# Delta-rule inverses in a hybrid decoder step: a level-by-level merge on TensorE against 32x32 blocks solved on VectorE and joined on TensorE

## Chip, cores and metric

One Trainium2 chip, all 8 cores. The metric is the device time of the slowest core in microseconds (us), as the median of three runs. The trace is of one profiled execution, on its slowest core.

## What is computed

One inference step of a two-layer decoder. Layer 0 has differential attention (4 heads) and a gated DeltaNet (4 heads of width 128) side by side; layer 1 has a convolution module; each layer ends in a SwiGLU block. The change touches the DeltaNet alone. For every head and every chunk of tokens it computes

```python
decay = jnp.where(incl, jnp.exp(jnp.where(incl, diff, 0.0)), 0.0)
L = jnp.where(strict, jnp.einsum('...id,...jd->...ij', k_beta, k) * decay, 0.0)
t_inv = lax.linalg.triangular_solve(eye + L, ..., left_side=True, lower=True, unit_diagonal=True)
u = t_inv @ v_beta
w = t_inv @ (k_beta * jnp.exp(g)[..., None])
...
def step(S, xs):
    v_new = u_c - w_c @ S
    o = q_c @ S + attn_c @ v_new
    S = S * jnp.exp(gl)[..., None, None] + jnp.einsum('bhck,bhcv->bhkv', k_c, v_new)
```

The kernel uses chunks of 128 tokens (the rule is exact for any chunk length), so it inverts 8 chunks x 4 heads = 32 unit triangular matrices of 128x128, and then walks through the 8 chunks with a state S of 128x128 for each head.

## The kernel before

Every core computes all 1,024 tokens of keys and values (shifted so that its own 128 tokens come last) and its own rows of everything else. `plan()` (from L153) writes out one list of steps, `STEPS`; every engine runs through the same list in order and does its own part of each step. A step that is a job of TensorE writes one of 8 PSUM banks in turn (job number modulo 8). TensorE starts a job when the bank's earlier job is evicted (`evicted`), the others wait for `job_full`. So the order in `plan()` is the order of every engine's queue.

The stages: input projections (to 294 us, three matmuls for each product), then the delta stage with the prompt attention laid between its jobs (294 to 510 us), then the output projection `wo`, the SwiGLU block `gu`/`dn`, the convolution module `pw1`/`pc`/`pw2`, and the second SwiGLU block.

The jobs of the delta stage, each over the 4 heads of a chunk c:

- `R` (L675, evicted at L1350): log-decays. VectorE subtracts and masks, four instructions, ScalarE takes the exponent (L1003) into `low_a`. For the last two chunks more columns are made for the outputs (`attn_at`, `q_dec`).
- `kk` (L678, L1369): key products, multiplied by beta and decay: the mask matrix, in `low_a`.
- `ginit` (GpSimd, L1645) and `x` at level 0: the inverse `inv` starts as the identity with its first off-diagonal.
- levels 1 to 6 (L682 to L707): `x` = `low_a` times `inv`, `t` = `inv` transposed, both evicted by ScalarE (L1011, L1016), then `p` = their product, of which VectorE copies the blocks that this level adds, under a mask (`copy_predicated`, L1388). Level 6 touches 64x64 quarters only (L1390). Two chunks go side by side; `low_a` and `inv` have four buffers.
- the scan: `vt`, `kt` (transposes of values and keys, ScalarE), `ks` (keys times state, VectorE L1398), `vn` (inverse times values, ScalarE L1035), `sa` (state update, VectorE L1407). A `ks` waits for the last `sa`.
- outputs: `kq`, `o` for the last two chunks; `sgk`, `sgv` for the sample token.

The attention's steps are `sc` (scores, VectorE L1427 and L1429), `mx` (maximum, L1438), `ex` (exponent, ScalarE L1051), `ca` and `cb` (weighting of the two maps, L1447 to L1451), `at` (transposes), `av` (values). The second number of `sc` is the map, the first the head or, for 4, the halo tokens of all heads. `qconv`, `l2q`, `qn` prepare the DeltaNet's queries. `ha`, `hb` sum squares, `an`, `gn` scale and gate, `woa` is the half of `wo` that needs attention only. `fill` holds these steps, `fill_at` the levels behind which they go.

The weights are streamed by SyncE in the order of `LOADS` into 8 slots: `w_out` in two parts, then those of the SwiGLU block, each load waiting for the job that used the slot last (L491 to L512).

## Time and profile before

| | us |
|---|---|
| median of 3 runs | 889.55 (887.65 to 890.71) |
| profiled execution, its own time | 888.43 |
| its span on the slowest core | 886.3 (cores: 880.8 to 886.3) |
| TensorE matmul busy | 822.6 (93%) |
| VectorE busy | 372.8 (42%) |
| ScalarE busy | 273.3 (31%) |
| GpSimd busy | 137.6 (16%) |
| mean granted TensorE clock | 0.971 of 2.4 GHz |

PE is TensorE, DVE is VectorE, ACT is ScalarE, POOL is GpSimd. A matmul of this kernel in f32 shows as two records; a transpose as one. The profiled execution is 1.1 us below the median of the runs. Matmul records overlap, so that a busy share of nearly one says that the queue never ran dry, not that the array is full; the distance from one start to the next tells what a record costs.

### The profile page before, as it was taken

The numbers are of one execution on the slowest core, as the hardware profiler recorded it, in microseconds if no ns is written. First come the engines' busy times: TensorE is split into PE (matmuls) and PEld (weight loads), VectorE is DVE, ScalarE is ACT, GpSimd is POOL, SyncE is SP. The second block draws the span as 40 slices with busy tenths as digits, with TensorE's granted clock in tenths as the row PEclk, the third lists the DMA queues.
The fourth block names the chain that finished last, engine by engine and source line by source line (L and its number), as shares of the span: only waits on it lengthen the run. The fifth ranks groups of instructions, "written<-read, shape, count | busy, mean of one in ns | idle before, by whom it ended". The sixth has DMA issues, their size and how long they took to land. (4 is left out here: it accounts for less than half of the span.)

```text
span 886.3 us, 14714 instructions; the slowest of 8 cores (880.8 to 886.3 us)
## 1 busy us (share of the span) xinstructions
PE 822.6 (93%) x6172; PEld 784.5 (89%) x6172; DVE 372.8 (42%) x844; ACT 273.3 (31%) x584; POOL 137.6 (16%) x158
## 2 busy tenths in 40 slices
PE   2579999999999999998999999999999788999995
PEld 1359999999999878888899999999999787999995
DVE  0392440667442686666643432222015983222101
ACT  2441122146643347545454321000001043200001
POOL 1143341132424100000000004400000820000000
PEclk9888999999999999999999999999999999999998
DMA  6960614232121500000202399954899700775501
GB/s 136 211 207 25 184 49 144 81 131 75 52 81 41 190 1 1 1 1 1 96 1 45 125 294 335 357 196 138 289 333 310 272 8 19 288 280 209 204 1 24
DMA packets 20000, 120.45 MB, mean 136 GB/s; under 512 B 3116, under 2 KB 9008, under 8 KB 13536
## 3 DMA queue, kind: packets, MB, share of 16 engines
q1 hardware_dynamic: 18256, 107.98, 37.2%
q0 software_dynamic: 1680, 11.54, 3.8%
q8 instruction: 49, 0.80, 0.4%
q14 instruction: 15, 0.12, 0.0%
HBM read 117.76 MB, written 2.67 MB: 136 GB/s over the span
## 5 line engine op out<-in xcount | busy, mean ns | idle before, releaser
L545 PE MATMUL bank<-xn_room,big 128*128 128x160 f32 (+1 forms) x912 | 118.2, 288 | 0.0
L545 PEld LDWEIGHTS bank<-xn_room,big 128*128 128x128 f32 x912 | 115.3, 191 | 0.0
L1606 POOL TENSOR_TENSOR wl<-ring,wh 128x1040 fp32r<-128x1040 f32 x28 | 73.1, 2623 | 156.8 <-ACT wh L870 156.7
L578 PE MATMUL bank<-gdn_room 128*128 128x128 f32 (+1 forms) x704 | 87.0, 273 | 4.0 <-DVE gdn_room L1388 3.9
L578 PEld LDWEIGHTS bank<-gdn_room 128*128 128x128 f32 (+1 forms) x704 | 80.4, 188 | 8.9 <-issue 8.2
L567 PE MATMUL bank<-xh,wh 128*128 128x384 f32 (+3 forms) x384 | 68.8, 323 | 6.0 <-ACT wh L870 6.0
L567 PE MATMUL bank<-xl,wh 128*128 128x384 f32 (+3 forms) x384 | 65.8, 314 | 5.6 <-DVE xl L1146 5.6
L567 PEld LDWEIGHTS bank<-xh,wh 128*128 128x128 f32 x384 | 60.1, 196 | 10.4 <-ACT wh L870 6.1
L567 PE MATMUL bank<-xh,wl 128*128 128x384 f32 (+3 forms) x384 | 66.0, 315 | 1.1 <-POOL wl L1606 1.1
L1518 DVE TENSOR_TENSOR xn_room<-bank,xn_room 128x160 f32<-128x160 f32 (+1 forms) x44 | 13.6, 309 | 124.2 <-PE bank L545 112.8
L567 PEld LDWEIGHTS bank<-xl,wh 128*128 128x128 f32 x384 | 59.7, 195 | 6.0 <-DVE xl L1146 6.0
L567 PEld LDWEIGHTS bank<-xh,wl 128*128 128x128 f32 x384 | 60.1, 195 | 1.6 <-POOL wl L1606 1.6
L1099 ACT ACTIVATE xn_room<-xn_room 128x160 f32<-128x160 f32 (+1 forms) x44 | 14.3, 325 | 145.5 <-DVE xn_room L1518 145.5
L545 PE MATMUL bank<-xn_room,gdn_room 128*128 128x160 f32 (+1 forms) x384 | 49.6, 291 | 0.0
L545 PEld LDWEIGHTS bank<-xn_room,gdn_room 128*128 128x128 f32 x384 | 49.3, 191 | 0.0
L1011 ACT ACTIVATE gdn_room<-bank 128x512 f32<-128x512 f32 (+1 forms) x48 | 26.9, 561 | 61.2 <-PE bank L578 61.0
L807 PE MATMUL bank<-xn_room,big 128*128 128x160 f32 (+1 forms) x352 | 44.0, 287 | 0.0
L1086 ACT ACTIVATE xn_room<-xn_room 128x160 f32<-128x160 f32 (+1 forms) x32 | 10.4, 324 | 108.5 <-DVE xn_room L1498 95.7
L807 PEld LDWEIGHTS bank<-xn_room,big 128*128 128x128 f32 x352 | 43.7, 191 | 0.0
L1498 DVE TENSOR_TENSOR xn_room<-xn_room,bank 128x160 f32<-128x160 f32 (+1 forms) x24 | 7.5, 310 | 84.4 <-PE bank L807 76.6
L545 PE MATMUL bank<-xn_room,ring 128*128 128x160 f32 (+1 forms) x320 | 40.9, 289 | 0.0
L545 PEld LDWEIGHTS bank<-xn_room,ring 128*128 128x128 f32 x320 | 40.6, 191 | 0.0
(355 smaller groups left out, 1336.4 us busy)
## 6 DMA issues: line engine op xcount, KB each, us to landing
big<-in_w_gu SPq DMA_DIRECT2D x14, 2048.0 KB, 9.6
ring<-in_w_in SPq DMA_DIRECT2D x28, 520.0 KB, 4.1
big<-in_w_dn SPq DMA_DIRECT2D x8, 1408.0 KB, 6.0
gdn_room<-in_w_gu SPq DMA_DIRECT2D x4, 2048.0 KB, 15.7
...
```

Source lines behind the costliest of these rows:

```text
L545: mm = pe.matmul(out[0][:, u * E:u * E + E - c0], w[:, 2 * (j % 2) + u, k, :], xf[:, k, c0:E], start=(k == 0), stop=(k == KD - 1))
L567: mm = pe.matmul(out, lhs(w, v, k), rhs(w, v, k), start=(n == 0 and k == 0), stop=(n == 2 and k == KD - 1))
L578: mm = pe.matmul(out(b4(*job), h), lhs(h), rhs(h), start=True, stop=True)
L807: mm = pe.matmul(b[:, 0:E - c0], w[:, j, :], hid[:, j, c0:E], start=(j == 0), stop=(j == KF - 1))
L1011: act.activation(prod[c % 2][0:n, :, 0:n], b4(*st)[0:n, :, 0:n], ACT.Copy).then_inc(ev(*st), 1)
L1086: act.activation(xsq[:, n, c0:E], x[:, n, c0:E], ACT.Square).then_inc(n_squared, 1)
L1099: act.activation(g, g, ACT.Silu).then_inc(gate_done, 1)
L1498: dve.tensor_tensor(d, d, b_of(*st)[:, 0:E - c0], ALU.add).then_inc(ev(*st), 1)
L1518: dve.tensor_tensor(g, b[:, 0:E - c0], r, ALU.mult).then_inc(gate_scaled, 1)
L1606: pool.tensor_tensor(wl[:, s, :], w_raw[:, s, :], wh[:, s, :].bitcast(F32), ALU.subtract).then_inc(wl_done, 1)
```

## The change

The levels go. All eight `R` and `kk` are made first, into eight buffers `low_a` and `inv`. The 128 diagonal blocks of 32x32 (8 chunks, 4 heads, 4 blocks) are brought by four VectorE transposes into a layout with one block in every partition, `blk_l` (`tin`), and all are inverted at once, column by column, in 31 pairs of instructions (`solve`). Six transposes bring the result back, four into `inv` and two more, `blk_m`, in the orientation that TensorE needs (`tout`). Then TensorE joins 32 to 64 (`x5`, `p5`, four jobs each of 16 products of 32x32) and 64 to 128 (`x6`, `t6`, `p6`, one of each for two chunks). The scan follows as one sequence over all eight chunks. Attention steps stand between the pieces of `solve` and between the scan's jobs. The decay columns of the last chunk's output are made later, in a job `Rq` of their own. The mask table `merge`, its load and its cast go. The scan's buffers `k_dec`, `v_beta`, `v_new` move into slot 1 of the weights, so only `w_out` part 0 is loaded at the start of the stage (`EARLY_LOADS` 1), and the slots are used in another order.

```diff
-    for p in range(NB // 2):
-        c, d = 2 * p, 2 * p + 1
...
+    for c in range(NB):
+        s += [("R", c), ("kk", c)]
+    s += [("binit",), ("tin",)]
+    beside = [scores(0, 0), [("mx", 0, 0)] + scores(0, 1), [("ex", 0, 0), ("mx", 0, 1), ("qconv", 0)], scores(1, 0) + [("ex", 0, 1)],
+              [("mx", 1, 0), ("ca", 0)] + scores(1, 1), [("ex", 1, 0), ("cb", 0), ("mx", 1, 1)], across(0) + [("ex", 1, 1), ("qconv", 1)],
+              [("ca", 1), ("qconv", 2)], [("qconv", 3)], [("qconv", H)]]
+    cuts = [round(n * (BLK - 1) / len(beside)) for n in range(len(beside) + 1)]
+    for n, jobs in enumerate(beside):
+        s += [("solve", cuts[n], cuts[n + 1])] + jobs
+    s += [("tout",)]
+    s += [("x5", g, u) for g in range(2) for u in range(2)] + scores(2, 0) + [("cb", 1)]
+    s += [("p5", g, u) for g in range(2) for u in range(2)] + [("l2q", 0), ("l2q", 1), ("mx", 2, 0), ("x6", 0), ("t6", 0)]
+    s += turned(0) + [("x6", 1), ("t6", 1), ("p6", 0), ("qn",)] + turned(1) + [("p6", 1)]
+    fill = {(0, 0): (across(1) + scores(2, 1), [("ex", 2, 0), ("mx", 2, 1)]), (0, 1): ([("x6", 2), ("t6", 2)], [("ex", 2, 1), ("ca", 2)]),
...
+    for c in range(NB):
+        for n, job in enumerate(("ks", "vn", "sa")):
+            jobs, then = fill.get((c, n), ([], []))
+            s += [(job, c)] + jobs + then
+    s += [("state_out",), ("woa", 2), ("woa", 3), ("hb", 0), ("hb", 1), ("gn",)]
...
-EARLY_LOADS = 2
+EARLY_LOADS = 1
-SLOT = [n % 2 if n < EARLY_LOADS else (2, 3, 4, 5, 6, 7, 0, 1)[(n - EARLY_LOADS) % 8] for n in range(len(LOADS))]
+SLOT = [0 if n < EARLY_LOADS else (2, 3, 5, 4, 1, 6, 7, 0)[(n - EARLY_LOADS) % 8] for n in range(len(LOADS))]
...
+                elif kind == "x5":
+                    g, u = args
+                    pe.wait_ge(solved, 6)
+                    lo, hi = slice(64 * u, 64 * u + BLK), slice(64 * u + BLK, 64 * (u + 1))
+                    for n in range(16):
+                        m = 16 * g + n
+                        mm = pe.matmul(b[lo, BLK * n:BLK * (n + 1)], low_all[hi, m, lo], inv_all[hi, m, hi], start=True, stop=True)
+                elif kind == "p5":
+                    g, u = args
+                    wait_evicted(pe, "x5", g, u)
+                    lo = slice(64 * u, 64 * u + BLK)
+                    for n in range(16):
+                        mm = pe.matmul(b[lo, BLK * n:BLK * (n + 1)], blk_m[lo, 16 * g + n, :], prod5[g][lo, n, :], start=True, stop=True)
...
-                elif kind == "p":
-                    c, lv = args
-                    wait_full(dve, *st)
-                    if lv < LEVELS - 1:
-                        dve.copy_predicated(inv[c % 4], merge[:, lv, :].unsqueeze(1).to_broadcast([P, H, P]), b4(*st)).then_inc(ev(*st), 1)
...
+                elif kind == "tin":
+                    for c in range(NB):
+                        wait_evicted(dve, "kk", c)
+                    for q in range(P // BLK):
+                        r = slice(BLK * q, BLK * (q + 1))
+                        step.lagged(dve.transpose(blk_l[r], low_all[r, :, r].rearrange("p n m -> p m n")))
+                    step.settle()
+                    dve.wait_ge(blk_ones, 1)
+                elif kind == "solve":
+                    for j in range(*args):
+                        shape = [P, j + 1, BLK - 1 - j]
+                        t, v = blk_tmp[:, 0:j + 1, j + 1:BLK], blk_v[:, 0:j + 1, j + 1:BLK]
+                        step(dve.tensor_tensor(t, blk_l[:, j, j + 1:BLK].unsqueeze(1).to_broadcast(shape),
+                                               blk_v[:, 0:j + 1, j:j + 1].to_broadcast(shape), ALU.mult))
+                        step(dve.tensor_tensor(v, v, t, ALU.add))
+                elif kind == "tout":
+                    dve.wait_ge(inv_zeroed, 1)
+                    for q in range(P // BLK):
+                        r = slice(BLK * q, BLK * (q + 1))
+                        dve.transpose(inv_all[r, :, r].rearrange("p n m -> p m n"), blk_v[r].rearrange("p a i -> p i a")).then_inc(solved, 1)
+                    for q in (0, 2):
+                        r = slice(BLK * q, BLK * (q + 1))
+                        dve.transpose(blk_m[r].rearrange("p n a -> p a n"), blk_v[r]).then_inc(solved, 1)
```

`step` makes VectorE wait for the instruction before. `x6` and `p6` are written like `x5` and `p5`, with eight products of 64x64, and `t6` transposes the eight upper quarters.

How this moves VectorE's queue, at the start of the stage. Before (`merge` is the mask table, `xn_room` and `side` hold the score maps, `gdn_room` masks and inverses):

```order
L1319 SCALAR_TENSOR_TENSOR big<-side,gcw,big 128x1024
L1359 SCALAR_TENSOR_TENSOR gdn_room<-bank,cum,low 128x128 x8
L1376 SCALAR_TENSOR_TENSOR gdn_room<-bank,nbeta,gdn_room 128x128 x8
L1383 COPY_PREDICATED gdn_room<-merge,bank 128x512 x2
L1427 SCALAR_TENSOR_TENSOR xn_room<-bank,side 128x512
L1427 SCALAR_TENSOR_TENSOR xn_room<-bank,side 128x256
L1429 SCALAR_TENSOR_TENSOR xn_room<-bank,side 128x256
L1388 COPY_PREDICATED gdn_room<-merge,bank 128x512 x2
L1438 TENSOR_REDUCE soft<-xn_room 128x1
```

Now, some way into `solve` (its two lines are L1419 and L1421; `ring` holds the blocks):

```order
L1421 TENSOR_TENSOR ring<-ring 128x2x30
L1419 TENSOR_TENSOR ring<-ring 128x3x29
L1421 TENSOR_TENSOR ring<-ring 128x3x29
L1475 SCALAR_TENSOR_TENSOR xn_room<-bank,side 128x512
L1475 SCALAR_TENSOR_TENSOR xn_room<-bank,side 128x256
L1477 SCALAR_TENSOR_TENSOR xn_room<-bank,side 128x256
L1419 TENSOR_TENSOR ring<-ring 128x4x28
L1421 TENSOR_TENSOR ring<-ring 128x4x28
L1419 TENSOR_TENSOR ring<-ring 128x5x27
```

Between the first and the second kind of attention work there were masked copies that wait for TensorE; now there are small dependent instructions that wait for nothing but each other.

TensorE's queue in the middle of the stage. Before, levels of two chunks with the attention between (L578 are products over heads, L701 the transposes `t`, L757 `at`, L748 `sc`):

```order
L578 MATMUL bank<-gdn_room,xn_room 128x128 x4
L701 MATMUL bank<-ident,gdn_room 128x128 x4
L578 MATMUL bank<-gdn_room,xn_room 128x128 x4
L701 MATMUL bank<-ident,gdn_room 128x128 x4
L578 MATMUL bank<-gdn_room 128x128 x4
L757 MATMUL bank<-ident,side 128x128 x8
L748 MATMUL bank<-big,head_room 128x512 x2
L578 MATMUL bank<-triu,decay 128x128 x4
L578 MATMUL bank<-gdn_room 128x128 x8
```

Now, from the last scores of the solve's part to the second `x6` (L762 `sc`, L771 `at`, L698 `x5`, L704 `p5`, L681 `l2q`, L711 `x6`, L715 `t6`, L728 `vt` and `kt`):

```order
L762 MATMUL bank<-big,head_room 128x512 x8
L771 MATMUL bank<-ident,xn_room 128x128 x8
L698 MATMUL bank<-gdn_room 32x32 x64
L762 MATMUL bank<-big,head_room 128x512 x2
L704 MATMUL bank<-ring,xn_room 32x32 x64
L681 MATMUL bank<-side,ones 128x320
L681 MATMUL bank<-side,ones 128x324
L711 MATMUL bank<-gdn_room 64x64 x8
L715 MATMUL bank<-ident,gdn_room 64x64 x8
L728 MATMUL bank<-ident,big 128x128 x8
L711 MATMUL bank<-gdn_room 64x64 x8
L715 MATMUL bank<-ident,gdn_room 64x64 x8
```

The level products are gone from it; the 64 products of `x5` stand behind the whole solve.

VectorE's queue in the scan, in chunks 1 and 2 (L1446 evicts `ks`, L1455 `sa`, L1495 to L1497 are `ca`, L1499 `cb`, L1438 `p6`, L1486 `mx`):

```order
L1486 TENSOR_REDUCE soft<-side 128x1
L1455 SCALAR_TENSOR_TENSOR state<-state,cum_exp,bank 128x128 x4
L1495 RECIPROCAL soft<-soft 128x2
L1496 TENSOR_SCALAR soft<-soft,lam 128x1
L1497 TENSOR_SCALAR side<-side,soft 128x1024
L1446 SCALAR_TENSOR_TENSOR ring<-bank,nbeta_exp,ring 128x128 x4
L1475 SCALAR_TENSOR_TENSOR xn_room<-bank,side 128x512
L1475 SCALAR_TENSOR_TENSOR xn_room<-bank,side 128x192
L1477 SCALAR_TENSOR_TENSOR xn_room<-bank,side 128x192
L1499 SCALAR_TENSOR_TENSOR side<-side,soft 128x1024
L1486 TENSOR_REDUCE soft<-xn_room 128x1
L1438 COPY gdn_room<-bank 64x8x64
```

The evictions that the next scan job waits for stand in one queue with the attention's maxima and weightings.

## Rows read from the trace of the kernel before

**Rows 1.** Windows: us, busy PE, PEld, DVE, ACT, POOL (instructions), clock, DMA share, GB/s.

```profile
294.47:509.90 215.43, 206.19 (x1658) 183.71 (x1657) 124.46 (x305) 108.91 (x248) 8.09 (x15) 0.98 0.15 48
```

**Rows 2.** Groups by form, 294 to 515 us: count, busy us, mean ns, idle before.

```profile
L578 PE MATMUL bank<-gdn_room 128*128 128x128 f32 x608 | 79.9, 281 | 3.7 <-DVE gdn_room L1388 3.6
...
L701 PE MATMUL bank<-ident,gdn_room 128*128 128x128 f32 x160 | 24.5, 276 | 0.0
...
L578 PE MATMUL bank<-gdn_room,xn_room 128*128 128x128 f32 x160 | 21.9, 280 | 1.4 <-DVE gdn_room L1388 1.3
...
L578 PE MATMUL bank<-gdn_room 64*64 64x64 f32 x96 | 7.2, 221 | 0.3 <-DVE gdn_room L1388 0.3
```

**Rows 3.** Timeline, end of the stage: start us, us, engine, line, out<-in, count.

```profile
475.02 0.68 PE L578 MATMUL bank<-gdn_room,xn_room 64*64 64x64 f32 x8
475.63 0.41 PE L701 MATMUL bank<-ident,gdn_room 64*64 64x64 f32 x4
475.97 2.23 PE L578 MATMUL bank<-gdn_room 128*128 128x128 f32 x24
...
502.35 1.06 PE L578 MATMUL bank<-gdn_room 128*128 128x128 f32 x8
...
503.24 2.34 PE L593 MATMUL bank<-head_room,ring 128*128 128x160 f32 x16
503.44 1.12 DVE L1407 SCALAR_TENSOR_TENSOR state<-state,cum_exp,bank 128x128 f32<-128x128 f32 x4 [0.69 <-PE bank L578]
...
505.42 1.24 PE L780 MATMUL bank<-xn_room,ones 128*128 128x320 f32 x4
...
506.49 2.34 PE L593 MATMUL bank<-head_room,ring 128*128 128x160 f32 x16
...
509.90 1.33 PE L787 MATMUL bank<-head_room,ring 128*128 128x160 f32 x8 [1.07 <-DVE head_room L1490]
```

**Rows 4.** Timeline, first exponents and `kk` evictions.

```profile
297.69 1.15 ACT L1003 ACTIVATE gdn_room<-gdn_room 128x512 f32<-128x512 f32 x2
298.42 2.16 DVE L1376 SCALAR_TENSOR_TENSOR gdn_room<-bank,nbeta,gdn_room 128x128 f32<-128x128 f32 x8 [0.58 <-PE bank L578]
```

**Rows 5.** Timeline, two small dependent instructions of VectorE.

```profile
344.51 0.19 DVE L1337 TENSOR_REDUCE side<-side 128x12 f32<-128x36 f32 x1
...
344.74 0.17 DVE L1338 TENSOR_TENSOR new_s<-new_s,side 128x12 f32<-128x12 f32 x1
```

**Rows 6.** Groups by form, whole span.

```profile
L1299 DVE TENSOR_REDUCE head_room<-big 128x512 f32<-128x4096 f32 x2 | 15.0, 7504 | 0.1
...
L1239 DVE TENSOR_REDUCE head_room<-big 128x64 f32<-128x4096 f32 x2 | 8.8, 4420 | 0.1
...
L1035 ACT ACTIVATE gdn_room<-bank 128x512 f32<-128x512 f32 x8 | 4.8, 600 | 2.8 <-PE bank L578 2.8
...
L1490 DVE TENSOR_TENSOR head_room<-head_room 128x640 f32<-128x640 f32 x1 | 0.8, 824 | 0.0
```

**Rows 7.** Timeline, VectorE's attention work and a query convolution.

```profile
320.09 1.21 DVE L1427 SCALAR_TENSOR_TENSOR side<-bank,side 128x512 f32<-128x512 f32 x2 [0.88 <-PE bank L748]
...
321.21 0.41 DVE L1429 SCALAR_TENSOR_TENSOR side<-bank,side 128x256 f32<-128x256 f32 x1
...
324.38 1.20 DVE L1438 TENSOR_REDUCE soft<-side 128x1 f32<-128x1024 f32 x1
...
325.82 1.23 DVE L1331 SCALAR_TENSOR_TENSOR head_room<-side,gcw,head_room 128x159 f32<-128x159 f32 x3
```

**Rows 8.** Windows of 1 us; columns as in rows 1.

```profile
416.00:417.00 1.00, 0.00 (x0) 0.00 (x0) 1.00 (x4) 0.00 (x0) 0.00 (x0) 1.00 0.00 0
...
420.00:421.00 1.00, 1.00 (x7) 1.00 (x6) 0.00 (x0) 0.71 (x2) 0.00 (x0) 0.50 0.00 0
...
422.00:423.00 1.00, 1.00 (x12) 1.00 (x11) 0.00 (x0) 1.00 (x3) 0.00 (x0) 1.00 0.00 0
```

**Rows 9.** Timeline, the cast of the mask table.

```profile
63.94 2.82 DVE L1176 CAST merge<-side 128x896 uint8<-128x896 int32 x1
```

More of the change, by code:

```diff
@@ L186, in across @@
         return [("at", g, 0), ("at", g, 1)]
-    fill = [(scores(0, 0), [("mx", 0, 0), ("qconv", 0)]), (scores(0, 1), [("ex", 0, 0), ("mx", 0, 1), ("qconv", 1)]),
-            (scores(1, 0), [("ex", 0, 1), ("mx", 1, 0), ("qconv", 2)]), (scores(1, 1), [("ex", 1, 0), ("ca", 0), ("mx", 1, 1)]),
-            ([], [("ex", 1, 1), ("cb", 0), ("qconv", 3)]), (across(0), [("ca", 1), ("qconv", H)])]
-    for g in range(2, H + 1):
-        fill += [(scores(g, 0) + ([("l2q", 0), ("l2q", 1)] if g == 2 else []), [("cb", g - 1), ("mx", g, 0)] + ([("qn",)] if g == 2 else [])),
-                 (across(g - 1) + scores(g, 1), [("ex", g, 0), ("mx", g, 1)]), ([], [("ex", g, 1), ("ca", g)])]
@@ L194, in plan @@
-    fill += [([], [("cb", H)]), (across(H), [])]
-    fill_at = {0: range(1, LEVELS), 1: (1, 2, 4, 5), 2: (1, 2, 4, 5), 3: (1, 3, 5)}
-    def scan(c):
-        return [[("vt", c), ("kt", c), ("ks", c)], [("vn", c)], [("sa", c)]]
-    for p in range(NB // 2):
-        c, d = 2 * p, 2 * p + 1
-        before = scan(c - 2) + scan(d - 2) if p else []
-        ahead = [("R", c), ("R", d), ("kk", c), ("kk", d), ("ginit", c), ("ginit", d), ("x", c, 0), ("x", d, 0)]
-        if p == 0:
-            s += ahead
-        for lv in range(1, LEVELS):
-            jobs, then = fill.pop(0) if fill and lv in fill_at[p] else ([], [])
-            s += [("x", c, lv), ("t", c, lv), ("x", d, lv), ("t", d, lv)]
-            if before:
-                s += before.pop(0)
-            s += jobs
-            if p < NB // 2 - 1:
-                e, f = c + 2, d + 2
-                s += {2: [("R", e)], 3: [("R", f)], 4: [("kk", e)], 5: [("kk", f)], 6: [("ginit", e), ("ginit", f), ("x", e, 0), ("x", f, 0)]}.get(lv, [])
-            s += [("p", c, lv), ("p", d, lv)] + then
@@ L217, in plan, with turned @@
[L217 to L222 removed]
+    def turned(c):
+        return [("vt", c), ("kt", c)]
@@ L1655, in _ @@
                 elif kind == "sg_in":
-                    wait_full(pool, "x", NB - 2, LEVELS - 1)
-                    wait_full(pool, "x", NB - 1, LEVELS - 1)
+                    for u in range(2):
+                        wait_full(pool, "x5", 0, u)
+                    wait_full(pool, "x6", 0)
                     pool.dma_start(low_a[0], a["state_s"]).then_inc(s0_in, 16)
```

200 lines of the change are left out of this document (108 added, 92 removed).

## The prediction

> **What bounds the kernel now.** I read the busy time of the engines in the delta stage first, from its first TensorE instruction at 294.47 us to the first matmul of the output projection at 509.90 us. The reader should see that TensorE is busy for 206.2 of 215.4 us there and VectorE for only 124.5 [rows 1]. The grouped instructions say with what: 640 full-size records of the level jobs (608 and 160, less the 128 of `vn` and `sa`), 128 small ones (96 in the row, 32 with masks in the other buffer), and 160 full-size transposes [rows 2]. A full-size record takes 0.111 us (eight from 502.35 to 503.24), a 64-wide one 0.076 (eight from 475.02 to 475.63), a 64-wide transpose 0.085 (four to 475.97) [rows 3]. The stage is a TensorE queue that hardly ever stops.
>
> **What TensorE loses and gains.** Removed: 640 x 0.111 = 71.0, 128 x 0.076 = 9.7, 160 + 32 transposes of full size at 0.11 = 21.1 (the 32 are level 0, 4 for each of 8 chunks), 32 small ones 2.7; together 104.5 us. Added: `x6`, `t6` and `p6` for four pairs, each 32 records at 0.076 and 8 transposes at 0.085, 3.1 us, so 12.4; one more `R` job 0.9; and `x5` and `p5`, 128 matmuls of 32x32, 256 records. No row has a record that narrow. From below it is half of the 64-wide one (0.038), from above the same (0.076); I take 0.060, since from 128 to 64 columns it fell by a third, not by half: 15.4 us. TensorE's sum falls by about 76 us. If it stayed the bound, the stage would lose all of that. It does not, because what replaces the work is a chain. So I walk the new stage in order.
>
> **Decays and masks, 26.7 us.** VectorE now takes `R` and `kk` of one chunk after the other. Four evictions of either take 1.08 us (eight take 2.16), ScalarE's exponent lies between them, and `kk` starts 0.73 us after the exponent does [rows 4]. Per chunk: 1.08 + 0.03 + 0.73 + 1.08 = 2.92. The first chunk ends at 299.50, 5.0 us into the stage; seven more and 1.2 for the small extras of chunk 6 make 26.7. TensorE needs 1.8 us of each 2.92 and waits. The memsets on GpSimd (5,120 elements each partition) lie under this with room to spare.
>
> **Solving the 32x32 blocks, 66.1 us.** The 62 operations touch 2 x 5,456 elements. One of 640 elements took 0.824 us [rows 6]. With 1.04 ns for an element (the slope between 640 elements and the 12 that took 0.17) 0.157 are fixed, and dependent small ones start 0.04 after the last ended (0.23 apart at 0.19 long) [rows 5]. So 62 x 0.197 + 10,912 x 1.04 ns = 12.2 + 11.4 = 23.6. Around them go ten 32x32 transposes of 1,024 elements. No row has one. Both patterns step over memory: 512 bytes from element to element when reading the masks, 128 when reading the solution. The nearest rows are two reductions of 4,096 elements: the contiguous one takes 4.42 us, the one whose inner step is 2 KB takes 7.50, 1.08 and 1.83 ns per element [rows 6]. The bounds are then 1.2 and 2.0 us each; I take 2.0, as the pattern is of the second kind: 4 before, 8.1 us, and 6 behind, 12.2. The Trainium skill, page "SBUF — State Buffer", section "Door 1: The DMA port swizzle", says that accesses which each touch a new 16-byte line pay a penalty, and by it the slow value is right. The Trainium skill, page "Vector Engine (DVE) Microarchitecture Reference", section "The reshape front-end and per-opcode configuration", says that a transpose sustains one element per cycle per lane; by it the ten would take 12 instead of 20. Mixed with the solve is attention work that used to lie beside TensorE's: four score maps at 1.6 (1.21 + 0.41), four maxima at 1.2, four query convolutions at 1.6 (one cheap tap, three in 1.23), `ca` twice at 1.2, `cb` once and small ones 2.1, together 22.2 [rows 7]. All of it is VectorE, in order: 8.1 + 23.6 + 22.2 + 12.2 = 66.1. TensorE has under 10 us of work here and sleeps.
>
> **Joining, 28.4 us.** `x5` and `p5` 15.4, the two score jobs between them 1.8, `l2q` 1.1 (as the four records from 505.42), then two `x6`/`t6` pairs, two `p6`, and the token turns of two chunks 8.0. TensorE starts this at half clock: in the rows it idles in the us from 416, its clock is at 0.50 (1.2 GHz) from 420 to 421 with 7 records in that us, and from 422 at 1.00 (2.4 GHz) with 12 [rows 8]. About 4 us at half clock cost 2.1.
>
> **The scan, 88.4 us to the first `wo`.** Alone a chunk costs 6.5: `ks`, `vn` and `sa` each 1.09 from their start to the first eviction (502.35 to 503.44), two evictions by VectorE 1.12 each, ScalarE's 0.6, and three handovers of 0.13, as between exponent and `kk` [rows 3, 4, 6]. The jobs put between them cost more than they hide.
> Chunk 0: transposes and scores, 2.7, outlast the `ks` eviction by 1.3. `ca` of group 2 stands ahead of the `sa` eviction on VectorE and waits for an exponent that itself stands behind two evictions of ScalarE, 3.3. Together 11.1.
> Chunk 1: a late `ks` eviction (1.9, behind `cb`), and the maximum ahead of `sa`'s (2.2): 10.6.
> Chunk 2: VectorE holds `ca` of group 3 until 3.3 after the start, evicts `ks` to 4.4, scores and `cb` to 7.1. Only then come TensorE's transposes of that group and scores to 9.9, VectorE's last scores and maximum to 12.0, `sa`'s eviction: 13.2.
> Chunk 3: `ca` of group 4 to 2.9, `ks` to 4.0, `Rq` 1.8 and two exponents 1.2 to 7.3, and behind those ScalarE's `vn` eviction to 7.9, `sa` 1.0, turns and `av` 3.0: 11.8.
> Chunk 4 is TensorE's: three jobs at 0.9, three `av` at 2.1, the turns 0.9: 10.0.
> Chunk 5: `ha` outlasts its gap by 1.2, `an` delays the next `ks` eviction: 8.4. Chunk 6: `sgv` and `o` (2.7) stand ahead of `sa` in a gap of 0.9: 8.4.
> Chunk 7: `vn` ends at 3.3, two `woa` jobs 2.2, `o` 1.8, `sa` 0.9, two more `woa` 2.2, `hb` 1.1, and 3.4 from there to `wo` for root and gate: 14.9. Before, that 3.4 (506.49 to 509.90) was covered by the second `woa` pair but for 1.07 [rows 3]; now the pair stands ahead of `hb`.
>
> Sum: 26.7 + 66.1 + 28.4 + 88.4 = 209.6 against 215.4, **5.8 us less**. The mask table's load and cast go too (2.82 us on VectorE near 64 us [rows 9]); TensorE then waits for weights that ScalarE and GpSimd round, so I count 0.4. The rest of the kernel, 376 us, is unchanged: the weight loads of the feed-forward block wait for events of the scan that come before the first `wo`, as they did (slot 4 for `ks` 7, slots 6 and 7 for the state stores), so nothing is late there. Against the profiled execution's 888.4 us this gives 882.2; the median of the three runs is 1.1 above that execution, so **883.3**.
>
> **Rivals.** (a) *Quick transposes*: at 1.2 us each the gain is 8 us more, 875.3. For it speaks that no arithmetic is done; against it the strided rows [rows 6]. (b) *The joining starts cold and stays cold*, the case on the slower side: TensorE has slept 60 us, and records so narrow may neither go below the 64-wide 0.076 nor bring the clock back. At half clock the trace shows 7 records where it shows 12 at full, so 256 x 0.076 x 12/7 = 33.4 instead of the 17.5 I counted, 15.9 more: 899.2. It decides against the change where `x5` and `p5` together take over 23.7 us. For it speaks that nothing else feeds TensorE there; against it that the drop near 418 was over by 422 [rows 8]. The Trainium skill, page "TensorEngine Tiling (Array Packing)", section "Instruction Overhead", says that a matmul of one column takes as long as one of 60; by that the 0.076 alone would add 4 us. (c) *The column read of the solve is slow*: each multiplication reads one element of a row of 32 and repeats it. If that runs at the strided 1.83 ns, 5,456 elements cost 4.1 us more: 887.4, within the measurement of no change. (d) *The gain is real but given back*: `w_out` part 1 is no longer loaded at the start of the stage but only when the last scores are read, and the feed-forward weights queue behind it; if the loads ended 6 us late, 889.3.
>
> **How the numbers follow.** My case 0.45, (a) 0.2, (b) 0.15, (c) 0.12, (d) 0.08. A measurement of this kernel can tell about 0.3%, 2.7 us, from no change. My case is only 6 us deep on a sum of a hundred waits, so of its 0.45 I give 0.35 to faster, 0.07 to the same and 0.03 to slower; (a) is faster; (b) slower; (c) 0.08 same, 0.04 slower; (d) 0.02 same, 0.06 slower. That makes 0.55, 0.17, 0.28. The range reaches from (a) with short records (256 x 0.038, 5.6 less, 870) to (b) and a little over: 870 to 902.
>
> **What would show it.** The first `wo` at about 504 us; VectorE near fully busy from 295 to 387 us while TensorE is near idle from 322 to 387; transposes of about 2 us; `x5` and `p5` within 18 us; scan chunks of 13 us falling to 8. A stage still full of TensorE work, or a first `wo` after 512 us, would make me wrong.

## The result, and the profile after

The changed kernel is 1.1% slower: the ratio to the kernel before is 1.011, 95% interval 1.0084 to 1.0136, so small but clear of the noise; that is about 10 us more, where 6 us less was forecast. Disturbed runs, in which the cores of one die had a lower clock than the others, are left out here and below, and of e16, whose profiled execution was disturbed, only the four cores of the other die are read. The profiled execution took 897.57 us, 9.1 more than that of before (888.43). Its slowest core is core 5. All rows of after are from it unless another is named.

The stage in four windows cut where the prediction cut it, first the decays and masks, then the solve with its transposes, the joining, and the scan up to the first `wo` (columns: us, then busy time of PE, PEld, DVE, ACT, POOL with instructions, granted clock, DMA share, GB/s):

```profile
296.75:323.05 26.30, 23.85 (x144) 17.05 (x143) 18.40 (x70) 8.31 (x16) 4.67 (x4) 0.90 0.22 81
323.05:387.44 64.39, 4.07 (x12) 2.10 (x11) 60.76 (x115) 10.51 (x17) 0.00 (x0) 0.50 0.00 0
387.44:419.71 32.27, 32.27 (x360) 26.85 (x360) 8.39 (x15) 10.70 (x28) 1.62 (x3) 0.50 0.04 11
419.71:518.47 98.76, 86.52 (x576) 72.63 (x576) 48.37 (x129) 39.25 (x103) 1.60 (x3) 0.84 0.34 107
```

Against [rows 1], TensorE's busy time fell from 206.2 to 146.7 us and the stage still grew from 215.4 to 221.7. The last column but two tells why: 0.98 before, 0.50 in the solve and in all of the joining, 0.84 in the scan. The remaining 2.9 us of the 9.2 in the span are outside. The stage begins 2.3 us later on this core (over the eight cores it begins at 282 to 297 us, before at 290 to 295; no run shows why this one is late), and what follows the first `wo` takes 377.0 instead of 376.4.

VectorE before and behind the solve (timeline; the solve is lines 1419, multiplication, and 1421, addition):

```profile
323.18 7.65 DVE L1411 STREAM_TRANSPOSE ring<-gdn_room 32x1024 f32<-32x1024 f32 x4
330.92 0.19 DVE L1419 TENSOR_TENSOR ring<-ring 128x31 f32<-128x31 f32 x1
...
335.35 0.32 DVE L1421 TENSOR_TENSOR ring<-ring 128x156 f32<-128x156 f32 x1
...
368.73 0.32 DVE L1419 TENSOR_TENSOR ring<-ring 128x156 f32<-128x156 f32 x1
...
374.66 8.78 DVE L1426 STREAM_TRANSPOSE gdn_room<-ring 32x1024 f32<-32x1024 f32 x4
383.47 3.82 DVE L1429 STREAM_TRANSPOSE xn_room<-ring 32x1024 f32<-32x1024 f32 x2
```

A transpose takes 1.9 to 2.2 us. A multiplication that reads a column takes what the addition takes: both are 0.32 us for 156 elements. Now TensorE in the joining (timeline), without a gap from its first record on:

```profile
358.46 1.94 PE L771 MATMUL bank<-ident,xn_room 128*128 128x128 f32 x8 [33.28 <-DVE xn_room L1499]
387.44 6.44 PE L698 MATMUL bank<-gdn_room 32*32 32x32 f32 x128 [27.04 <-DVE xn_room L1429]
393.81 3.78 PE L762 MATMUL bank<-big,head_room 64*128 64x512 f32 x4
397.52 6.47 PE L704 MATMUL bank<-ring,xn_room 32*32 32x32 f32 x128
403.92 2.51 PE L681 MATMUL bank<-side,ones 128*128 128x320 f32 x4
406.36 1.97 PE L711 MATMUL bank<-gdn_room 64*64 64x64 f32 x16
...
419.71 2.07 PE L585 MATMUL bank<-state,big 128*128 128x128 f32 x8
```

The four records of `l2q` (line 681) take 2.44 us from the first start to the next job's; in [rows 3] four of that size took 1.1. Eight full-size ones are shown with 1.06 there and with 2.07 at 419.71. The clock itself (windows of 2 us, columns as above, the clock last but two):

```profile
318.00:320.00 2.00, 1.72 (x2) 0.50 (x2) 1.23 (x6) 1.02 (x3) 0.00 (x0) 0.50 0.00 0
...
396.00:398.00 2.00, 2.00 (x11) 0.49 (x11) 0.98 (x3) 0.00 (x0) 0.00 (x0) 0.50 0.00 0
...
418.00:420.00 2.00, 2.00 (x17) 1.88 (x17) 0.18 (x1) 1.25 (x5) 0.00 (x0) 0.50 0.00 0
...
424.00:426.00 2.00, 2.00 (x8) 0.87 (x7) 1.08 (x3) 1.25 (x3) 0.00 (x0) 1.00 0.03 8
...
434.00:436.00 2.00, 2.00 (x3) 0.67 (x2) 1.84 (x6) 0.00 (x0) 0.00 (x0) 0.51 0.00 0
...
442.00:444.00 2.00, 2.00 (x13) 1.30 (x12) 1.73 (x4) 0.58 (x2) 0.00 (x0) 1.00 0.03 8
452.00:454.00 2.00, 2.00 (x15) 1.78 (x14) 2.00 (x3) 0.60 (x1) 0.00 (x0) 0.50 0.00 0
...
468.00:470.00 2.00, 1.45 (x7) 1.48 (x8) 2.00 (x7) 0.00 (x0) 0.00 (x0) 0.54 0.00 0
...
476.00:478.00 2.00, 2.00 (x17) 2.00 (x16) 0.00 (x0) 1.59 (x8) 0.00 (x0) 1.00 1.01 102
```

It is at 0.50 (1.2 GHz) from 318 to 422 us, although TensorE shows as busy all the time from 387 on. It comes back, falls again near 434, 451 and 468, each time about a gap of TensorE of 1.3 to 2.5 us, and is at 1.00 from 476. Behind the gap of 3.25 us ahead of the first `wo` it falls once more (0.50 from 520 to 522). One core is an experiment of its own: on core 0 of the same execution the clock came back some 10 us behind `p5`'s start, its joining took 26.8 instead of 32.3 and its scan 94.5 instead of 98.8.

### The profile page after: what moved, and what is told of

Same layout as the page of the kernel before. It is cut to its first block and busy times, and to the rows that moved or that the text cites. A ratio compares the mean times of both kernels' runs of the same rounds, so it can differ in the third digit from the quotient of the medians.

```text
span 895.5 us, 13380 instructions; the slowest of 8 cores (876.4 to 895.5 us)
## 1 busy us (share of the span) xinstructions
PE 765.2 (85%) x5604; PEld 720.9 (81%) x5604; DVE 383.8 (43%) x867; ACT 233.5 (26%) x500; POOL 136.9 (15%) x153
## 5 line engine op out<-in xcount | busy, mean ns | idle before, releaser
L552 PE MATMUL bank<-xn_room,big 128*128 128x160 f32 (+1 forms) x800 | 103.0, 288 | 0.0
L552 PEld LDWEIGHTS bank<-xn_room,big 128*128 128x128 f32 x800 | 101.1, 191 | 0.0
L552 PE MATMUL bank<-xn_room,ring 128*128 128x160 f32 (+1 forms) x432 | 56.5, 288 | 0.0
L552 PEld LDWEIGHTS bank<-xn_room,ring 128*128 128x128 f32 x432 | 54.9, 191 | 0.0
L1125 ACT ACTIVATE xn_room<-xn_room 128x160 f32<-128x160 f32 (+1 forms) x44 | 14.3, 326 | 145.5 <-DVE xn_room L1566 145.4
L821 PE MATMUL bank<-xn_room,big 128*128 128x160 f32 (+1 forms) x352 | 43.9, 287 | 0.0
L821 PEld LDWEIGHTS bank<-xn_room,big 128*128 128x128 f32 x352 | 43.7, 191 | 0.0
L613 PE MATMUL bank<-big,ones 128*128 128x384 f32 (+1 forms) x48 | 21.3, 619 | 23.3 <-ACT big L870 23.3
L1112 ACT ACTIVATE xn_room<-xn_room 128x160 f32<-128x160 f32 (+1 forms) x32 | 10.4, 325 | 109.8 <-DVE xn_room L1546 97.0
L1601 DVE SCALAR_TENSOR_TENSOR xn_room<-xn_room,vec 128x128 f32<-128x128 f32 x120 | 38.9, 402 | 0.0
L613 PEld LDWEIGHTS bank<-big,ones 128*128 128x128 f32 x48 | 12.9, 276 | 30.6 <-issue 22.8
```

Source lines behind the costliest of these rows:

```text
L552: mm = pe.matmul(out[0][:, u * E:u * E + E - c0], w[:, 2 * (j % 2) + u, k, :], xf[:, k, c0:E], start=(k == 0), stop=(k == KD - 1))
L613: mm = pe.matmul(b[:, 0:c1 - c0], ones[:, :], x_square[ch][:, k, :], start=(k == 0), stop=(k == KD - 1))
L821: mm = pe.matmul(b[:, 0:E - c0], w[:, j, :], hid[:, j, c0:E], start=(j == 0), stop=(j == KF - 1))
L1112: act.activation(xsq[:, n, c0:E], x[:, n, c0:E], ACT.Square).then_inc(n_squared, 1)
L1125: act.activation(g, g, ACT.Silu).then_inc(gate_done, 1)
L1601: step.lagged(dve.scalar_tensor_tensor(d, s, vcol(V_WDW + q, k), d, ALU.mult, ALU.add))
```

## The experiments

Theory **T1**: what was lost is TensorE's granted clock, and nothing else of note. Rival **T2**: the handovers and VectorE's order make the stage long, and TensorE's speed hardly matters. The tool for it is an *idle matmul*: ones by the identity, full size, written into the PSUM bank that the next job overwrites, read by nobody. It adds work and takes no wait away.

**The first four.** `SPARE` holds the number of idle matmuls ahead of a job's data wait:

```
+SPARE = {("x5", 0, 0): 72}                               # e1
+SPARE = {("ks", 1): 4, ("vn", 1): 2, ("vn", 2): 8, ("vn", 3): 10, ("at", 4, 0): 3, ("ks", 7): 4}   # e2; e3 has both
+                for n in range(SPARE.get(st, 0)):
+                    pe.matmul(b[:, 128 * (n % 4):128 * (n % 4 + 1)], ones[:, :], ident[:, :], start=True, stop=True)
...
                 elif kind == "x5":
+                    for q in range(2, 6) if (g, u) == (0, 0) else ():        # e1, e3
+                        pe.wait_ge(solved, q)
+                        for n in range(8):
+                            pe.matmul(b[:, 128 * (n % 4):128 * (n % 4 + 1)], ones[:, :], ident[:, :], start=True, stop=True)
                     pe.wait_ge(solved, 6)
```

e1, before the joining: 

> The changed kernel, with full-size matmuls of ones and the identity, read by nobody, put on TensorE before x5: 72 at once behind the last transposes of the solve, then 8 after each of the second to fifth output transposes, so that TensorE is busy from about 360 us to x5. Theory T1 (what was lost is TensorE's clock: 0.50 from 320 to 422 us): the granted clock is 1.00 when x5 starts at about 387; the two score jobs behind it take 1.8 instead of 3.8, l2q 1.1 instead of 2.4, the rest of the joining 8.0 instead of 13.3, so the joining (first x5 to ks of chunk 0) is about 23.7 instead of 32.3 even if x5 and p5 stay at 6.4 each, and the first two jobs of the scan save 1.9 more: 887 to 890. Rival T2 (the chain of handovers and VectorE's order make the stage long, TensorE's speed does not): joining 30 or more, time 896 to 902, as the changed kernel without them.

e2, in the scan: 

> The changed kernel, with idle matmuls only in the gaps of the scan (4 before ks of chunk 1, 2 before vn of chunk 1, 8 before vn of 2, 10 before vn of 3, 3 before the last transposes, 4 before ks of 7), none in the joining. T1: the clock still comes back only near 422, but stays at 1.00 from there to the end of the stage; chunks 1, 2 and 3 take about 11, 13.5 and 12 instead of 13.7, 17.2 and 14.3, so 8 us less: 889 to 892. T2: chunks 1 to 3 keep their lengths (the gaps are waits for VectorE and ScalarE), and the idle matmuls add up to 3 us where they outlast a gap: 897 to 903.

e3, both: 

> Both sets of idle matmuls together. T1: the two savings add, 10 in the joining and 8 in the scan, about 881 (878 to 885), faster than the kernel before. T2: 896 to 904.

e4, as e1 with 32x32 matmuls: 

> As the first of these, but each idle full-size matmul is replaced by two of 32x32 with 32 columns (144, then 16 after each transpose), about as much time of TensorE: 144 x 2 records x 0.050 = 14.4 us, where the full-size ones take 16 at full clock. T1 in the form that narrow records do not bring the clock back: 0.50 still when x5 starts and until about 422, time as the changed kernel, 896 to 901. T1 in the form that any activity brings it back after long enough: clock 1.00 at x5, time as the first. T2: 896 to 901, whatever the clock.

Measured. Joining is from the first `x5` to `ks` 0, scan from there to the first `wo`, on the slowest core of the profiled execution and, in brackets, over all eight.

| kernel | ratio to before (95%) | profiled run, us | joining | scan |
|---|---|---|---|---|
| changed | 1.011 (1.0084 to 1.0136) | 897.57 | 32.3 (26.8 to 32.3) | 98.8 (94.5 to 98.8) |
| e1 | 1.0047 (1.0016 to 1.0078) | 899.43 | 29.4 (22.7 to 29.4) | 102.0 (94.6 to 102.0) |
| e2 | 1.0002 (0.9984 to 1.0021) | 890.26 | 32.3 (all) | 88.4 (88.4 to 88.8) |
| e3 | 0.9969 (0.9946 to 0.9991) | 885.75 | 27.9 (22.7 to 29.2) | 93.8 (86.8 to 93.8) |
| e4 | one run | 898.76 | 32.3 (all) | 97.9 (97.9 to 99.0) |

e2 speaks plainly for T1: windows from `ks` to `ks` of chunks 0 to 3 and from there to `wo`, core 7:

```profile
421.16:433.84 12.68, 12.59 (x94) 10.31 (x93) 6.79 (x17) 7.23 (x17) 0.00 (x0) 0.85 0.01 2
433.84:444.75 10.91, 10.91 (x76) 7.82 (x76) 8.95 (x18) 4.66 (x13) 0.00 (x0) 1.00 0.01 2
444.75:457.63 12.88, 11.61 (x106) 8.29 (x105) 9.55 (x21) 6.46 (x16) 0.00 (x0) 1.00 0.14 31
457.63:469.16 11.53, 10.66 (x90) 10.46 (x91) 6.00 (x17) 6.78 (x23) 0.00 (x0) 1.00 0.58 157
469.16:509.76 40.60, 35.78 (x278) 33.46 (x277) 16.67 (x57) 13.64 (x36) 1.60 (x3) 1.00 0.67 207
```

Chunks 1 to 3 took 13.7, 17.2 and 14.3 in the changed kernel and take 10.9, 12.9 and 11.5, although TensorE has more to do. T2 is refuted for the scan. e1 missed, and with it e3, whose times lie at 885 to 890 us where 878 to 885 was expected. The way in which e1 missed is instructive. Its clock (windows of core 0) was up, and went down with TensorE busy throughout:

```profile
362.00:364.00 2.00, 2.00 (x21) 2.00 (x20) 1.82 (x6) 0.83 (x1) 0.00 (x0) 1.00 0.00 0
...
388.00:390.00 2.00, 2.00 (x79) 2.00 (x76) 0.00 (x0) 1.18 (x2) 0.00 (x0) 1.00 0.04 8
390.00:392.00 2.00, 2.00 (x36) 1.50 (x31) 0.00 (x0) 1.18 (x2) 0.00 (x0) 0.83 0.00 0
392.00:394.00 2.00, 2.00 (x3) 0.33 (x1) 0.69 (x1) 0.00 (x0) 0.00 (x0) 0.50 0.00 0
...
420.00:430.00 10.00, 10.00 (x43) 6.77 (x42) 2.67 (x4) 4.06 (x8) 0.00 (x0) 0.50 0.00 0
```

and the timeline of the same core shows under what work:

```profile
383.04 4.05 PE L700 MATMUL bank<-ident,ones 128*128 128x128 f32 x32 [0.20 <-DVE gdn_room L1433]
387.05 3.93 PE L705 MATMUL bank<-gdn_room 32*32 32x32 f32 x128
390.91 3.43 PE L769 MATMUL bank<-big,head_room 64*128 64x512 f32 x4
394.27 6.47 PE L711 MATMUL bank<-ring,xn_room 32*32 32x32 f32 x128
```

At full clock the 128 records of `x5` take 3.93 us (0.031 each), and right behind them the clock falls and stays down for 40 us. e4 is the other half (core 7): with narrow idle matmuls from 358.53 on, the clock did not leave 0.50, neither here nor in the joining behind them.

```profile
362.00:372.00 10.00, 10.00 (x192) 10.00 (x191) 9.03 (x29) 0.00 (x0) 0.00 (x0) 0.50 0.01 2
```

So such records, one tile of the array at a time, did not bring the clock back (e4), and did not keep it (e1), unless something else at that moment took it away; the next runs are about that.

**Wide work among the narrow.** T1b: narrow records bring it down. T1c: something else at that time does. e5 puts real full-size jobs between the narrow ones, e6 idle matmuls, e7 both; e8 is e6 without the warming ahead:

```
# e5, e7: one order for the joining, nothing added
+    s += [("x5", 0, 0), ("x5", 0, 1), ("sc", 2, 0, 0), ("x5", 1, 0), ("sc", 2, 0, 1), ("x5", 1, 1), ("cb", 1), ("vt", 0)]
+    s += [("p5", 0, 0), ("kt", 0), ("p5", 0, 1), ("vt", 1), ("p5", 1, 0), ("kt", 1), ("p5", 1, 1), ("l2q", 0), ("l2q", 1), ("mx", 2, 0)]
+    s += [("x6", 0), ("t6", 0), ("x6", 1), ("t6", 1), ("p6", 0), ("qn",), ("p6", 1)]
...
# e6, e8: ahead of every 4th matmul of x5, p5, x6, p6 (e7: every 8th of x5, p5)
+                if n % every == every - 1:
+                    pe.wait_ge(evicted[J % 8], J // 8)      # J: the next job
+                    pe.matmul(bank[:, J % 8, 0:128], ones[:, :], ident[:, :], start=True, stop=True)
```

e5: 

> The kernel with both sets of idle matmuls, and the joining written in another order: the two score jobs and the four token turns of chunks 0 and 1 (1,0 of full width each) stand between the x5 and p5 jobs instead of behind them; no work is added. Theory T1b (narrow records do not keep the clock: with TensorE without a gap it fell from 1.00 to 0.50 about 4 us after x5 began and stayed down for up to 40 us): full-size work between them keeps it, the joining takes 18.7 at full clock (x5 and p5 3.9 each, 1.8, 1.1, 8.0) instead of 27.9 on the slowest core, and chunk 0 of the scan 3.5 less: about 871 (867 to 876). If one wide job of 0.9 us in two narrow ones is too little, the clock falls as before and the time is that of the kernel with both sets, 883 to 888. Theory T1c (the clock falls because of something else than the width of the records, such as what all cores together do at that time): no change either, 883 to 888.

e6: 

> The kernel with both sets of idle matmuls, in its old order, with one idle full-size matmul (0.22 us) before every fourth narrow one of x5, p5, x6 and p6, written into the next job's bank. They add 32 x 0.22 + 8 x 0.22 = 8.9 us to the joining. T1b: the clock stays at 1.00 in all of it, joining 18.7 + 8.9 = 27.6, no longer than the 27.9 measured without them, and chunk 0 and 1 of the scan at full clock, 3 to 4 us less: 879 to 884. T1c: the clock falls as before, joining 27.9 + 8.9 x 1.9 = 45: about 900.

e7: 

> The mixed order, and idle full-size matmuls before every eighth narrow one of x5 and p5 and every fourth of x6 and p6: 5.3 us more work in the joining. T1b: if the mixed order alone holds the clock, 5 us slower than it, 876; if it does not alone but does with these, joining 24, about 876 as well, faster than either set alone. T1c: about 893.

e8: 

> The kernel with idle matmuls in the scan only, with the full-size ones before every fourth narrow one of x5, p5, x6 and p6, and nothing that warms TensorE before x5. T1b: the clock is 0.50 when x5 starts and comes back inside x5 or soon behind it, since every 4 narrow ones (0.2 to 0.4 us) have a wide one; joining about 30, 885 to 890. If it stays at 0.50 through the joining, the joining takes 32.3 + 8.9 x 1.9 = 49, over 905.

All four fell short. e5: 889.59 us profiled, joining 30.6 (26.9 to 31.4 by core), the clock of its slowest core down from 392 us on. e6: ratio 1.0412 (1.0333 to 1.0491), joining 53.9 to 64.9. e7: 1.0272 (1.0247 to 1.0296), 45.3 to 52.9. e8: 943.41 us, 67.6 on seven cores and 59.0 on the eighth. What I had not counted is the change between narrow and wide. e6, timeline at full clock:

```profile
387.37 0.43 PE L712 MATMUL bank<-gdn_room 32*32 32x32 f32 x8
387.73 0.49 PE L593 MATMUL bank<-ident,ones 128*128 128x128 f32 x2
388.15 0.43 PE L712 MATMUL bank<-gdn_room 32*32 32x32 f32 x8
```

A group of eight narrow records and two wide takes 0.78 us (387.37 to 388.15), while the same records among their own kind take 8 x 0.031 + 2 x 0.111 = 0.47: two changes cost 0.31. The Trainium skill, page "TensorEngine Tiling (Array Packing)", section "Key Properties", says that a change of the tiling mode drains TensorE; the trace agrees, with these 0.31 us. So in a mixture TensorE spends much of its time on the changes, and neither T1b nor T1c is decided by it. The four show only that mixing is no cure.

**Using more of the array.** The blocks of `x5` for the upper and the lower half (u of 0 and 1) lie in other rows and columns of the array and other banks. e9 lets one job issue both in turn, and `p5` alike; the evictions of both halves then wait for the pair's last matmul:

```
                     for n in range(16):
                         m = 16 * g + n
-                        mm = pe.matmul(b[lo, BLK * n:BLK * (n + 1)], low_all[hi, m, lo], inv_all[hi, m, hi], start=True, stop=True)
+                        for u in range(2):
+                            lo, hi = slice(64 * u, 64 * u + BLK), slice(64 * u + BLK, 64 * (u + 1))
+                            mm = pe.matmul(b_of("x5", g, u)[lo, BLK * n:BLK * (n + 1)], low_all[hi, m, lo], inv_all[hi, m, hi], start=True, stop=True)
...
```

e10 computes `x5` with full-size matmuls and copies out the quarters in use; e11 changes the end of the stage, `("woa", 2), ("woa", 3)` behind `("hb", 0), ("hb", 1)`; e12 joins e10's `x5`, e9's `p5` and e11. All stand on e3.

e9: 

> The kernel with both sets of idle matmuls; the matmuls of x5(g,0) and x5(g,1), and of p5(g,0) and p5(g,1), alternate, so that neighbours lie in different rows and columns of the array and write different banks. If such neighbours run at the same time, 128 records of x5 take about 2.0 us instead of the 3.9 measured at full clock, and the clock, which fell about 4 us after x5 began, may stay at 1.00: joining 14.9 to 19 on every core, 868 to 876. If they run one after the other, x5 takes 3.9, the clock falls as before, and the time is that of the kernel with both sets, 884 to 888.

e10: 

> The kernel with both sets of idle matmuls; x5 is computed with full-size matmuls (8 jobs of 4, low_a of 128x128 by the inverse with its four diagonal blocks), of which ScalarE copies the two quarters that are used; p5 stays narrow. TensorE's x5 takes 64 x 0.111 = 7.1 instead of 3.9. T1b (records of 32 columns and rows bring the clock down, not TensorE's idleness): the clock stays at 1.00 through x5 and, p5 being only 3.9 us of narrow work between full-size jobs, probably behind it: joining 18.7 + 3.2 = 21.9 on every core where it was 22.6 to 31.6 by core, 876 to 881. If p5 alone brings it down, joining 26 to 35, 884 to 890.

e11: 

> The kernel with both sets of idle matmuls, and the second pair of output projections on the attention half (16 records of 160 columns, 2.2 us) behind hb instead of ahead of it. By the prediction's own step on chunk 7, the root and the gate behind hb (3.4 us) are then covered but for 1.1, and the first wo comes 2.2 us earlier: from the ks of chunk 7 to wo 12.7 instead of 14.9, 882 to 884. If the chain does not start at hb (a rival: the last evictions of o set it), no change, 884 to 887.

e12: 

> Both sets of idle matmuls, x5 at full size, p5 in two alternating tiles, and the second pair behind hb. T1b: clock at 1.00 from before x5 to the end of the stage, joining 20 to 22, scan 86.8 - 2.2 = 84.6 to the first wo; stage 26.3 + 64.3 + 21 + 84.6 = 196 instead of 221.7: 870 to 876, faster than the kernel before by 1.7%. If the clock still falls in p5, 880 to 886.

| kernel | ratio to before (95%) | profiled run, us | joining | scan |
|---|---|---|---|---|
| e9 | 0.9762 (0.9745 to 0.9778) | 870.89 | 15.0 (all) | 86.8 (all) |
| e10 | 0.9967 (0.9949 to 0.9985) | 889.71 | 29.9 (24.8 to 30.2) | 93.9 (86.8 to 93.9) |
| e11 | two runs | 883.52 | 27.8 (24.4 to 29.4) | 92.6 (85.6 to 92.6) |
| e12 | 0.9768 (0.9749 to 0.9788) | 872.62 | 20.2 (all) | 85.6 (all) |

e9, the joining in one window and its records (core 6):

```profile
388.34:403.34 15.00, 14.99 (x361) 12.23 (x360) 8.40 (x15) 9.51 (x26) 1.63 (x3) 1.00 0.09 24
```

```profile
388.34 2.21 PE L710 MATMUL bank<-gdn_room 32*32 32x32 f32 x128
390.48 1.98 PE L780 MATMUL bank<-big,head_room 64*128 64x512 f32 x4
392.39 2.21 PE L720 MATMUL bank<-ring,xn_room 32*32 32x32 f32 x128
394.54 1.35 PE L688 MATMUL bank<-side,ones 128*128 128x320 f32 x4
```

The same 128 records take 2.21 us instead of 3.93, so neighbours do run side by side, and the clock stays at 1.00 through the joining, on every core. Nothing but the issue of `x5` and `p5` and the wait of their evictions differs between e3 and e9, so what else goes on at that time does not bring the clock down by itself: T1c falls. e10 shows that `p5` one block at a time is enough to lose it: full-size `x5` up to 394 us, `p5` in 4.90, then 0.50. e11 moved `wo` 1.2 us nearer to `ks` 7 (13.7 instead of 14.9 on every core), not 2.2: the chain to `wo` did not start at `hb` alone. In e14 below, which has the same order, `hb` waits 0.70 us for the squares that ScalarE makes behind the eviction of `o`.

**The missing corners.** Which share has each part? The alternating tiles (t) with no idle matmuls, with e2's, with e1's, and with both and e11's order:

e13: 

> The changed kernel with x5(g,0) and x5(g,1), and p5(g,0) and p5(g,1), alternating between two tiles of the array, and no idle matmuls at all. TensorE starts x5 at half clock. Theory S (the sleep in the solve and the gaps of the scan each cost their own share): x5 and p5 take about 3.7 each at half clock instead of 6.4, the joining 27 instead of 32.3, and the scan keeps its drops (98.8): 891 to 895. Rival N (the narrow records one after the other were the whole cause): the clock comes back within about 5 us of the start of x5 and stays, joining about 19, scan about 88: 874 to 878.

e15: 

> Alternating tiles and the idle matmuls of the scan only. S: joining 27 from a cold start (22 on a core where the clock comes back early), chunk 0 of the scan 12.4, the rest at full clock (76): 881 to 885. N: as the alternating tiles alone, 874 to 878.

e16: 

> Alternating tiles and the idle matmuls before x5 only. S: joining 15.0 at full clock, chunk 0 10.9, then the clock falls in the gap before ks of chunk 1 and again in those before vn of 2 and 3, as in the changed kernel: scan about 96 to 98, 878 to 882. N: the scan holds its clock, about 88: 870 to 873.

e14: 

> Alternating tiles, both sets of idle matmuls, and the second pair of output projections behind hb: joining 15.0, the scan as without the pair's move but 13.7 instead of 14.9 from ks of chunk 7 to wo, so 1.2 less than the alternating tiles with both sets (870.9): 867 to 870. The drop of the clock for some 6 us at about 486 us that six of eight cores show there, behind the woa pair, should be gone, as it is in both runs that have the pair behind hb.

| kernel | ratio to before (95%) | joining, by core | scan, by core |
|---|---|---|---|
| e13: t | 1.0128 (0.9843 to 1.0413) | 26.6 (all) | 98.0 to 102.0 |
| e15: t, scan's | one run, 886.48 us | 26.6 (all) | 88.2 to 93.9 |
| e16: t, joining's | 0.9896 (0.9864 to 0.9927) | 15.0 | 92.0 to 94.6 |
| e14: t, both, e11's order | 0.9754 (0.9712 to 0.9795) | 15.0 (all) | 85.6 (all) |

Theory N fell, and S held in what it says of the parts: the sleep before `x5`, the single tiles and the gaps of the scan each have a share. Its totals were a little low for e13 (898.0 us profiled, 891 to 895 expected, as the scan lost up to 3 us more than in the changed kernel) and for e15 (886.5 against 881 to 885). The tiles alone gain 5.7 us in the joining (`x5` 3.63 at half clock instead of 6.44), and the interval of e13 is too wide to tell its time from the changed kernel's. **e14 is the shortest: 868.4 us profiled, 2.5% below the kernel before**, with the new solve. Its ratio can't be told from those of e9 and e12, whose intervals overlap with it; what sets it apart from e9 is a scan 1.2 us shorter on every core. Besides, the gap ahead of `wo` is 1.07 us in it and not 3.25, and the clock does not fall behind it, as it does on core 6 of e9 (0.50 from 490 to 492). Its stage, core 2, joining and scan:

```profile
387.49:402.50 15.01, 14.99 (x361) 12.24 (x361) 8.41 (x15) 9.52 (x26) 1.63 (x3) 1.00 0.09 24
402.50:488.07 85.57, 79.99 (x639) 68.90 (x638) 48.03 (x130) 39.42 (x106) 1.60 (x3) 1.00 0.40 116
```

That is 17.3 and 13.2 us less than in the changed kernel, and the profiled run is 29.2 shorter.

**Part of the array, or length of the stretch?** Two more runs cross the two:

```
-                        for u in range(2):                              # e17: on e14, every matmul twice
+                        for r, u in enumerate((0, 1, 0, 1)):
-                    for n in range(16):                                 # e18: on e11, most of u = 1 left out
+                    for n in range(16 if u == 0 else 1):
```

e17: 

> The fastest kernel so far (alternating tiles, both sets of idle matmuls, the second pair behind hb), with every matmul of x5 and p5 issued twice, so that each takes 4.4 us instead of 2.2 with two tiles working. Theory D (what matters is how much of the array works at a time): the clock stays at 1.00, joining 15.0 + 4.4 = 19.4, about 873. Theory L (what matters is how long the narrow stretch lasts): 4.4 us is longer than the 3.9 of one tile at a time, after which it fell, so it falls here too, joining 27 to 34 on most cores, 880 to 890.

e18: 

> Both sets of idle matmuls, the second pair behind hb, one tile at a time, and 15 of 16 matmuls of x5(g,1) and p5(g,1) left out (so the lower 64 rows of each inverse are not joined): 34 matmuls each, about 2.1 us. D: one tile at a time still brings the clock down, joining 20 to 28 by core, 875 to 884. L: the narrow stretches are as short as those of the alternating tiles, the clock stays at 1.00, joining 14.9, 868.

e18 leaves the lower half of each inverse unjoined, so that only its time is of use. It took 875.96 us; the clock fell on all eight cores, joining 22.1 to 23.0. Its rows on core 0, and one window (columns as above):

```profile
384.04 2.21 PE L705 MATMUL bank<-gdn_room 32*32 32x32 f32 x68
386.18 1.98 PE L769 MATMUL bank<-big,head_room 64*128 64x512 f32 x4
388.09 3.15 PE L711 MATMUL bank<-ring,xn_room 32*32 32x32 f32 x68
```

```profile
388.00:390.00 2.00, 2.00 (x48) 1.92 (x48) 1.83 (x4) 0.00 (x0) 0.00 (x0) 0.70 0.00 0
```

`x5` is as long as in e9 (2.21 us) and so are the scores behind it, and still the clock falls in `p5`. So L is refuted: two such stretches of 2.2 us lose the clock in one tile and keep it in two (e9, e14).

e17 took 885.85 us; the clock fell on all eight cores as well, joining 25.9 to 33.0. By the numbers that refutes D, two tiles for 4.4 us losing the clock. But its `x5` is not without a gap (core 6):

```profile
383.71 3.09 PE L710 MATMUL bank<-gdn_room 32*32 32x32 f32 x182
388.08 2.23 PE L710 MATMUL bank<-gdn_room 32*32 32x32 f32 x74 [1.28 <-issue]
```

All 256 records are there, and on every core 0.64 to 1.28 us without work lie between the 182nd and the next, with no wait in the profile that explains them. Among full-size work such a gap did not lower the clock (1.09 us in e14's scan, at 1.00 throughout); whether it does among narrow records no run shows. So D is refuted only if the gap is not to blame. Of the four cases, one tile for 3.9 or 2.2 us and two tiles for 4.4 or 2.2 us, only two tiles for 2.2 us kept the clock. What rule joins them is left open.

## Why the prediction was wrong

The step that failed is the clock's: "About 4 us at half clock cost 2.1", and no clock at all in the scan. I read the fall near 418 and its end by 422 [rows 8] as the size of the thing. There the work around the gap was full-size; here 32x32 records follow a sleep of 27 us, and the clock did not come back for 35 us. The sum, mended by what the runs show:

- *Decays and masks*: 26.7 forecast, 26.3 measured. Right, by the chain that was walked: VectorE, ScalarE's exponent, VectorE. VectorE itself is busy for only 18.4 us of it.
- *Solving*: 66.1 forecast, 64.4 measured. Right in size: transposes 1.9 to 2.2, so rival (a) fell; multiplications cost as additions, so (c) fell. That the strided patterns would be slow came from [rows 6], and is not shown as the cause. The prediction has six transposes reading the solution in steps of 128 bytes; the two into `blk_m` read it in order and step only when writing, and take 1.91 each as well (3.82 for two). No run has a transpose without a step on either side. Of the two rules of the Trainium skill that were weighed, the times fit the penalty of the page "SBUF — State Buffer", section "Door 1: The DMA port swizzle". By the other, one element per cycle, of the page "Vector Engine (DVE) Microarchitecture Reference", section "The reshape front-end and per-opcode configuration", a transpose would take 1.2 us by estimate, and the measured 1.9 to 2.2 decide against it for these patterns.
- *Joining*: 28.4 forecast, 32.3 measured, from two errors of opposite sign. A narrow record takes 0.031 at full clock, below even my lower end of 0.038. So at full clock the joining would be 3.9 + 1.9 + 3.9 + 1.4 + 7.4 = 18.5, where I had 26.3; this is an estimate from e1's `x5` and e9's other rows, as no run kept the clock through single tiles. And half clock cost 32.3 - 18.5 = 13.8, not 2.1.
- *Scan*: 88.4 forecast, 98.8 measured. With the clock kept it is 86.8 on every core of e9, with 10.9, 10.9, 12.9, 11.5, 10.0, 7.2, 8.4 and 14.9 by chunk, against 11.1, 10.6, 13.2, 11.8, 10.0, 8.4, 8.4 and 14.9 forecast. The walk over the handovers was sound in its lengths; only chunk 5 was off by more than 0.3. (The idle matmuls cost about 0.5 of it: chunk 1 takes 10.4 on core 0 of the changed kernel at full clock.) Half clock cost 12.0.

So the clock cost 25.8 us, 13.8 and 12.0, where 2.1 were counted. From 209.6: plus 23.7, less 7.8 for the records, 1.6 for the scan, 0.4 and 1.7 for the first two parts, is 221.8; 221.7 was measured.

Rival (b) named the event, a joining that starts cold and stays cold, and its 899.2 us are near the 897.6 measured, but that nearness is luck. It priced only the narrow records, and put the turning point at 23.7 us for `x5` and `p5`; they took 12.8, 5.0 more than at full clock. The other 8.8 us of the joining's loss were in the wider work between and behind them, and 12.0 in the scan, which no rival had down as slow. Rival (d) fell: from the first `wo` the kernel takes 0.6 us longer, not 6. Of the signs given ahead, the transposes of 2 us and `x5` and `p5` within 18 us came true, and VectorE was nearly full in the solve (60.8 of 64.4 us), though not before it (18.4 of 26.3). The first `wo` came at 518 instead of 504, and one after 512 was named as what would refute me; the scan's chunks reached 17.2 where 13 was the most.
